# A gather ring that begins with three heads' v rows, and a quarter of the second group's v rows added by VectorE

### Which function is being tuned?

```python
def block(xt):                       # 128 tokens at a time, 8 heads, k = 16
    q = (xt @ w_q).reshape(TOKEN_BLOCK, PEER_HEADS, 2, PEER_HALF_DIM)
    sc = jnp.einsum('thcd,chnd->thcn', q, sub_keys, preferred_element_type=jnp.float32)
    top_s, top_i = lax.top_k(sc, k)
    cand_s = top_s[:, :, 0, :, None] + top_s[:, :, 1, None, :]
    cand_i = top_i[:, :, 0, :, None] * PEER_N_KEYS + top_i[:, :, 1, None, :]
    best_s, best_pos = lax.top_k(cand_s.reshape(TOKEN_BLOCK, PEER_HEADS, k * k), k)
    idx = jnp.take_along_axis(cand_i.reshape(TOKEN_BLOCK, PEER_HEADS, k * k), best_pos, axis=-1)
    g = jax.nn.softmax(best_s, axis=-1)
    pre = jnp.einsum('td,thkd->thk', xt, u[idx], preferred_element_type=jnp.float32)
    coef = (g * jax.nn.gelu(pre, approximate=False)).astype(v.dtype)
    return jnp.einsum('thk,thkd->td', coef, v[idx])
```

### Which lines change?

The late ring now begins with the v rows of three chunks (`LEAD`), and its buffers are used in the order early, keys, layer; the first 16 of them wait only for their own last users and not for the end of the dense part. After each late u chunk come up to two v chunks, as far as they trail by two (`LAG`). In group 1 (v chunks 16 to 31 of 32) VectorE takes every fourth row itself, and every second one in the last three chunks (`SHARED`), and adds it into the tile's input; the rest stay with TensorE. The pieces of routing between the four `combine` steps at the end of each group's attention are taken out; the group's own loop of pieces after them is 40 long in group 0, and in group 1 it runs until the early chunks are over, and 14 pieces more, and then weighs the first 16 chunks. ScalarE does the exponentials and the Gelu of these between two evacuations of the last tile.

```diff
+LEAD = 3
+LAG = 2
+SHARED = 3
...
-        gathered = early + [cut(late_at + n * D, D) for n in range((layer_end - late_at) // D)]
+        gathered = list(early)
+        FIRST_KEYS = len(gathered)
         gathered += [cut(keys_at + n * D, D) for n in range((2 * (first_at - keys_at)) // D)]
+        FIRST_LAYER = len(gathered)
+        gathered += [cut(late_at + n * D, D) for n in range((layer_end - late_at) // D)]
...
-        SEQ = [("u", k) for k in range(EARLY_CHUNKS)]
-        LATE_U = CHUNKS - EARLY_CHUNKS
-        v_next = 0
-        for m in range(LATE_U + 1):
-            upto = CHUNKS * (m + 1) // (LATE_U + 1)
-            SEQ += [("v", k) for k in range(v_next, upto)]
-            v_next = upto
-            if m < LATE_U:
-                SEQ.append(("u", EARLY_CHUNKS + m))
+        SEQ = [("u", k) for k in range(EARLY_CHUNKS)] + [("v", k) for k in range(LEAD)]
+        v_next = LEAD
+        for m in range(EARLY_CHUNKS, CHUNKS):
+            SEQ.append(("u", m))
+            for _ in range(2):
+                if v_next <= m - LAG:
+                    SEQ.append(("v", v_next))
+                    v_next += 1
+        SEQ += [("v", k) for k in range(v_next, CHUNKS)]
...
+        def on_vector(k, j):
+            return k >= EARLY_CHUNKS and j % (2 if k >= CHUNKS - SHARED else 4) == 1
...
-            return n % EARLY_BUFS if n < LATE else (n - LATE + EARLY_BUFS) % NB
+            return n % EARLY_BUFS if n < LATE else (n - LATE) % NB
...
-                if n == LATE:
+                if n == LATE + FIRST_KEYS:
+
+                    gp.wait_ge(s2_done[0], NA * G)
+                    gp.wait_ge(s2_done[1], NA * G)
+                    gp.wait_ge(pv2_done, NA * G)
+                if n == LATE + FIRST_LAYER:
 
                     gp.wait_ge(wo_done, 4 * NT)
                     gp.wait_ge(x2_added, 4 * NT)
                     gp.wait_ge(prep_evac, NP * NT)
...
+                    if n == 2 and g + 1 == G:
+                        for k in range(TG * H):
+                            exp_soft(k)
+                        for t in range(TG):
+                            gelu(H * t, H * t + H)
                     evac_prep(i, n)
...
+            def added(k):
+
+                t, c = divmod(k, H)
+                for j in range(TOPK):
+                    if not on_vector(k, j):
+                        continue
+                    n = place["v", k] + j
+                    s = c * TOPK + j
+                    dve.wait_ge(coef_done, k + 1)
+                    dve.wait_ge(landed[buf(n)], count_of[n])
+                    if v_at[k, j]:
+                        dve.wait_ge(vector_used, v_at[k, j])
+                    nc.vector.scalar_tensor_tensor(rows_of_tile(t), gathered[buf(n)][:], coef[:, t, s:s + 1],
+                                                   rows_of_tile(t), ALU.mult, ALU.add).then_inc(vector_used, 1)
...
                         yield from dots(k)
-                        for _ in range(2):
-                            if k_w < k:
-                                weigh(k_w)
-                                k_w += 1
-                    elif k % H == 1 and k > 1:
+                        while k_w <= (CHUNKS - 1 if k == CHUNKS - 1 else k - LAG):
+                            weigh(k_w)
+                            k_w += 1
+                        continue
+                    added(k)
+                    if k % H == 4 and k > H:
...
                 for n in range(4):
-                    side(5)
                     combine(i, n)
                 prep_norm(i)
-                side(6)
+                routed[i] = H
                 if g + 1 < G:
                     first_norm(g + 1)
-                    side(24)
-                routed[i] = H
+                    side(40)
+                else:
+                    while not early_over[0]:
+                        side(1)
+                    side(14)
+                    for k in range(TG * H):
+                        weigh(k)
```

More of the change, by code:

```diff
@@ L222, in build @@
         landed = [sem(f"gathered{i}") for i in range(NB)]
-        u_used = sem("u_used"); v_used = sem("v_used"); gelu_done = sem("gelu_done")
+        u_used = sem("u_used"); v_used = sem("v_used"); vector_used = sem("vector_used"); gelu_done = sem("gelu_done")
         coef_done = sem("coef_done"); diag_done = sem("diag_done"); acc_done = sem("acc_done")
@@ L425, in build @@
         CHUNKS = NT * H
-        SEQ = [("u", k) for k in range(EARLY_CHUNKS)]
-        LATE_U = CHUNKS - EARLY_CHUNKS
-        v_next = 0
-        for m in range(LATE_U + 1):
-            upto = CHUNKS * (m + 1) // (LATE_U + 1)
-            SEQ += [("v", k) for k in range(v_next, upto)]
-            v_next = upto
-            if m < LATE_U:
-                SEQ.append(("u", EARLY_CHUNKS + m))
+        SEQ = [("u", k) for k in range(EARLY_CHUNKS)] + [("v", k) for k in range(LEAD)]
[7 more added lines that the diff above has]
+        SEQ += [("v", k) for k in range(v_next, CHUNKS)]
+        assert sorted(SEQ) == sorted((kind, k) for kind in "uv" for k in range(CHUNKS))
         GATHERS = len(SEQ) * TOPK
@@ L437, in build @@
         place = {item: n * TOPK for n, item in enumerate(SEQ)}
+        def on_vector(k, j):
+            return k >= EARLY_CHUNKS and j % (2 if k >= CHUNKS - SHARED else 4) == 1
+        v_at, taken = {}, {False: 0, True: 0}
+        for k in range(CHUNKS):
+            for j in range(TOPK):
+                v_at[k, j] = taken[on_vector(k, j)]
+                taken[on_vector(k, j)] += 1
         def buf(n):
-            return n % EARLY_BUFS if n < LATE else (n - LATE + EARLY_BUFS) % NB
+            return n % EARLY_BUFS if n < LATE else (n - LATE) % NB
         turns, count_of, had, seen = [], {}, {}, {}
@@ L536, in _ @@
                     was, wk_, wj = gather_of(had[n])
-                    gp.wait_ge(u_used if was == "u" else v_used, TOPK * wk_ + wj + 1)
+                    if was == "u":
+                        gp.wait_ge(u_used, TOPK * wk_ + wj + 1)
+                    else:
+                        gp.wait_ge(vector_used if on_vector(wk_, wj) else v_used, v_at[wk_, wj] + 1)
                 table = a["peer_u_2" if kind == "u" else "peer_v_2"][0]
@@ L862, in second_attention, with exp_soft, gelu @@
                         first_norm(g + 1)
-                    evac_prep(i, n)
+                    if n == 2 and g + 1 == G:
[3 more added lines that the diff above has]
+                            gelu(H * t, H * t + H)
+                    evac_prep(i, n)
+            def exp_soft(k):
+                t, c = divmod(k, H)
+                cols = slice(c * TOPK, (c + 1) * TOPK)
+                act.wait_ge(soft_in, k + 1)
+                nc.scalar.activation(soft[:, t, cols], soft[:, t, cols], ACT.Exp,
+                                     accum_out=pstat[:, 0, k:k + 1]).then_inc(soft_exp, 1)
+            def gelu(k0, k1):
+                t = k0 // H
+                act.wait_ge(u_used, k1 * TOPK)
+                cols = slice((k0 % H) * TOPK, (k0 % H + k1 - k0) * TOPK)
+                nc.scalar.activation(coef[:, t, cols], coef[:, t, cols], ACT.Gelu).then_inc(gelu_done, k1 - k0)
             load_x(0)
@@ L875, in _ @@
                 second_attention(g)
-            def exp_soft(k):
-                t, c = divmod(k, H)
-                cols = slice(c * TOPK, (c + 1) * TOPK)
-                act.wait_ge(soft_in, k + 1)
-                nc.scalar.activation(soft[:, t, cols], soft[:, t, cols], ACT.Exp,
-                                     accum_out=pstat[:, 0, k:k + 1]).then_inc(soft_exp, 1)
-            def gelu(k0, k1):
-                t = k0 // H
-                act.wait_ge(u_used, k1 * TOPK)
-                cols = slice((k0 % H) * TOPK, (k0 % H + k1 - k0) * TOPK)
-                nc.scalar.activation(coef[:, t, cols], coef[:, t, cols], ACT.Gelu).then_inc(gelu_done, k1 - k0)
             def diagonals(k):
@@ L893, in diagonals @@
                 act.wait_ge(coef_done, k + 1)
-                for s in range(c * TOPK, (c + 1) * TOPK):
-                    n = H * TOPK * t + s
+                for j in range(TOPK):
+                    if on_vector(k, j):
+                        continue
+                    n, s = v_at[k, j], c * TOPK + j
                     if n >= 4:
@@ L899, in diagonals @@
                         .then_inc(diag_done, 1)
[L901 to L904, removed]
             k = TG * H
@@ L907, in _ @@
                 if kind == "v":
-                    if m == CHUNKS - 1:
-                        exp_soft(k)
-                        gelu(k, k + 1)
+                    if m == CHUNKS - LAG:
+                        exp_soft(CHUNKS - 1)
+                        gelu(CHUNKS - 1, CHUNKS)
                     diagonals(m)
@@ L945, in _ @@
             dense_over = [False]
+            early_over = [False]
             topped = [0]
@@ L1022, in weigh, with rows_of_tile @@
```

(46 more changed lines are left out.)

### What did one profiled run look like?

How to read it: one execution, slowest core, us unless ns; L and a number is a source line. 1 busy time by engine, 2 the same in 40 slices (tenths; PEclk the granted TensorE clock), 3 DMA queues, 4 the chain that set the end, 5 groups by cost and what they waited for, 6 DMA issues and landing times.

```text
span 2375.4 us, 21446 instructions
## 1 busy us (share of the span) xinstructions
PE 2063.2 (87%) x7292; PEld 1245.6 (52%) x7292; DVE 1170.0 (49%) x2970; ACT 534.7 (23%) x1314; POOL 1089.9 (46%) x1070
## 2 busy tenths in 40 slices
PE   6999999976699897987787689999899799999999
PEld 6767766574676665555565633434344344443444
DVE  0111134447688883679977454444444533333330
ACT  1011024321111110123331212222222222222222
POOL 2000000000334562556740177777777777777773
PEclk9899999697898988995698789999999899999999
DMA  5322334163776797897885399999999999999995
GB/s 159 107 89 89 124 112 177 36 217 140 267 287 220 260 344 274 289 395 254 271 293 184 128 409 410 409 410 409 410 409 409 410 409 407 409 410 409 408 407 222
DMA packets 209051, 681.92 MB, mean 287 GB/s; under 512 B 20144, under 2 KB 20144, under 8 KB 208944
## 3 DMA queue, kind: packets, MB, share of 16 engines
q0 software_dynamic: 148032, 537.87, 58.5%
q1 hardware_dynamic: 57968, 135.80, 15.8%
q10 hardware_dynamic: 2944, 6.89, 0.8%
HBM read 677.33 MB, written 3.15 MB: 286 GB/s over the span
## 4 chain that ended last, share of the span: by engine, by line
PE 62%; DMA 15%; DVE 13%; POOL 4%; issue 4%; ACT 2%; ACTq 0%; SPq 0%; DVEq 0%; PEldq 0%; POOLq 0%
PE ps L1461 61%; DMA sb_arena<-in_peer_v,sb_idx 8%; DMA sb_arena<-in_peer_u,sb_idx 4%; POOL sb_arena L540 4%; DVE sb_arena L1010 3%; DMA sb_wring<-in_w_out 1%; DMA sb_gains<-in_norm_g 1%; DVE sb_arena L1405 1%; DMA sb_wring<-in_w_up_attn 1%; DMA sb_wring<-in_w_in 1%; DVE sb_arena L987 1%; DVE sb_arena L996 0%; DVE sb_arena L992 0%; PE ps L1770 0%; DVE sb_arena L956 0%
## 5 line engine op out<-in xcount | busy, mean ns | idle before, releaser
L1461 PE MATMUL ps<-sb_arena 128*128 128x512 f32 (+6 forms) x3040 | 1143.1, 531 | 139.4 <-DMA sb_arena<-in_peer_v,sb_idx 96.2
L540 POOL DMA_INDIRECT sb_arena<-in_peer_u,sb_idx x512 | 579.2, 1131 | 977.7 <-DVE sb_idx L1000 502.0
L1461 PEld LDWEIGHTS ps<-sb_arena 128*128 128x128 f32 (+3 forms) x3040 | 554.9, 195 | 701.5 <-issue 653.5
L1010 DVE CUSTOM_DVE_ANT_0 sb_arena<-sb_arena 128x1024 f32<-128x1024 f32 x512 | 617.4, 1224 | 583.0 <-DMA sb_arena<-in_peer_u,sb_idx 569.7
L540 POOL DMA_INDIRECT sb_arena<-in_peer_v,sb_idx x512 | 498.4, 973 | 273.0 <-issue 135.0
L1461 PE MATMUL ps<-sb_arena,sb_wring 128*128 128x256 f32 (+2 forms) x2816 | 532.3, 351 | 33.0 <-issue 19.1
L1461 PEld LDWEIGHTS ps<-sb_arena,sb_wring 128*128 128x128 f32 x2816 | 466.5, 200 | 86.6 <-issue 24.4
L898 ACT ACTIVATE sb_arena<-sb_ident,sb_coef 128x128 f32<-128x128 f32 x512 | 203.0, 400 | 754.5 <-PE ps L1461 746.8
L1461 PE MATMUL ps<-sb_wring,sb_arena 128*128 128x512 f32 (+3 forms) x608 | 256.2, 579 | 33.3 <-DMA sb_wring<-in_w_out 11.5
L1461 PEld LDWEIGHTS ps<-sb_wring,sb_arena 128*128 128x128 f32 (+1 forms) x608 | 116.6, 195 | 163.1 <-issue 119.3
L1203 DVE TENSOR_REDUCE sb_stat<-ps 128x1 f32<-128x144 f32 (+3 forms) x32 | 16.2, 506 | 93.8 <-PE ps L1461 93.6
(11 more groups left out here) (219 smaller groups left out, 1068.8 us busy)
## 6 DMA issues: line engine op xcount, KB each, us to landing
sb_wring<-in_w_in SPq DMA_DIRECT2D x52, 1024.0 KB, 7.7
sb_wring<-in_peer_w_q SPq DMA_DIRECT2D x32, 1024.0 KB, 7.3
sb_wring<-in_w_o SPq DMA_DIRECT2D x16, 1024.0 KB, 7.0
sb_wring<-in_w_out SPq DMA_DIRECT2D x8, 1024.0 KB, 10.0
sb_arena<-in_peer_u,sb_idx POOLq DMA_INDIRECT x512, 9.6
sb_arena<-in_peer_v,sb_idx POOLq DMA_INDIRECT x512, 11.9
sb_arena<-in_x ACTq DMA_DIRECT2D x8, 512.0 KB, 7.8
sb_wring<-in_w_up_pool SPq DMA_DIRECT2D x4, 1024.0 KB, 7.3
```

Of the source, the lines that this page charges most:

```text
L540: nc.gpsimd.indirect_dma_start(gathered[buf(n)][:], None, table, bass.IndirectOffsetOnAxis(ap=idx[:, t, s:s + 1], axis=0))\
L1010: nc.vector.tensor_tensor_reduce(out=gathered[buf(n)][:], in0=gathered[buf(n)][:], in1=xn[:, t % TG, :], scale=1.0, scalar=0.0, op0=ALU.mu ...
L1461: return nc.tensor.matmul(o, l, r, start=start, stop=stop)
```

### How long did it take before?

| | before |
|---|---|
| median of 3 runs | 2375.72 us (2375.38 to 2379.17) |
| profiled execution, own time | 2377.2 us |
| span of its profile | 2375.4 us |
| mean granted TensorE clock | 0.909 of full |
| PE busy | 2063.2 us (87%) |
| DVE busy | 1170.0 us (49%) |
| POOL busy | 1089.9 us (46%) |
| ACT busy | 534.7 us (23%) |
| HBM read | 677.33 MB |

### Did it help?

Run time went down by 1.0%.

| | before | after |
|---|---|---|
| median | 2376.03 us (10 runs, 2367.51 to 2381.71) | 2351.75 us (10 runs, 2340.86 to 2364.47) |
| ratio after to before | | 0.9899, 95% interval 0.9875 to 0.9923 |
| span of the profiled execution | 2375.4 us | 2348.8 us |
| mean granted TensorE clock | 0.909 | 0.885 |
| PE / DVE / POOL busy | 2063.2 / 1170.0 / 1089.9 us | 1956.1 / 1262.6 / 1133.2 us |

The kernel became about 1% faster, 24 us; the prediction had 46 us. First the gathers of the late ring, which answer to the earlier trace rows: all instructions on the v table after the change, and the time from issue to landing of these.

The account below looks back on a forecast made before the run. From about 1354 us on the kernel was taken to be bound by the gathers. From 2375.7 us, 31 us ahead of them and 15 us behind them were taken off, giving 2330 us, range 2310 to 2352.

Parts of the forecast that it names:

- The remaining gathers keep their 1.286 us: Late ring after gather 71: gathers still issue every 1.286 us, so the 31 us gained before them are kept.
- The strongest way to the other side: At the 16 late u heads: VectorE's queue holds the ring up 3.4 us each, 54 us lost, 2384 us; slower 0.04.
- Ahead: Before and at the start of the late gathers: gather 71 issued near 1414 us against 1445 before, 31 us kept.
- the end of the dense part: Routing out from between the combines: 12 us off here, 12 in group 0; end near 1328 instead of 1352 us.
- The part on the ring: Ring of 23 buffers: first 48 v rows freed at 1.79 us each, so gather 71 comes 86 us after 1328.
- Early gathers: Before the dense part ends: sixteen buffers (6 early, 10 of keys) can be filled, worth 20 us.
- Behind: Kernel's end: with half the last three heads' rows moved, it comes about 3 us after the last landing; 15 us gained.
- ScalarE's early exponentials: Between ScalarE's evacuations: the exponentials put there may cost some us.

### Why the gain was half of what was predicted

The prediction was 2330 us (2310 to 2352) and the time 2351.75 us; the direction was right, the size was not. That the time still lies just inside the range is luck, as the loss came in a way that the prediction did not have. The main cause of the gain is that the kernel's end no longer waits for TensorE alone: half of the last three heads' v rows on VectorE gave 26.7 us. The new order, the earlier start and the moved routing gave 15.5 us together. The main cause of the shortfall is that VectorE's 52 additions in the heads before these made its dot products late, and the dots, run back to back, slowed GpSimd's gathers: 18.0 us were lost. "Lead" below means by how much earlier a gather of the late ring is issued than the one of the same number in the kernel before.

- *"The remaining gathers keep their 1.286 us" was the step that failed.* The 768 late rows were taken to be bound by the DMA at 409 GB/s all the way. Up to the 385th row that held: there the new order was 28.0 us ahead. From 1840 to 2025 us GpSimd issued 128 rows instead of 144 and the DMA fell to 371 GB/s; at the 529th row only 6.7 us of the lead were left. GpSimd waited for buffers only 2.4 us in all; its instruction took 1.62 us in the mean, and up to 1.98 us, beside back-to-back dots, and 0.94 us with VectorE quiet. With the additions kept to the last three heads the kernel took 2333.7 us; with all additions kept and the routing moved ahead of them it took 2334.6 us. Either takes back 17 to 18 us of the 22 us by which the forecast missed. The 4 to 5 us left are not pinned down; the lead ahead of this stretch, below, was smaller than forecast.
- *The strongest way to the other side named the right queue and the wrong victim.* It said that routing, dots and additions queue on VectorE and hold buffers, at each of the 16 late u heads. They did queue, but the buffers were free: nearly every gather followed the one before it after 0.30 us. The damage came through the length of GpSimd's instruction, most of it beside the dots of three heads: those that were routed after the additions had begun at 1810 us. The last of them was routed by 1970.6 us. It was 21 us of lead and not 54.
- *Ahead: 31 us of lead at the 71st gather were predicted, 24.3 were there, and 27 to 28 at the 65th and the 385th.* Of its parts the end of the dense part was mis-sized: 24 us were expected, half at each group, and the profiled run has 18.7, all from group 1. There TensorE's wait for the last norm fell by 13.9 us (18.50 to 4.58 us), near the 12 expected; the rest of the 18.7 us is not explained. Profiled executions of five kernels with the same dense part ended it between 1326.8 and 1345.9 us, and at the 385th row their leads were 17 to 28 us, so that one execution does not fix this term. In group 0 the norm came 10 us earlier (564.61 against 574.95 us) and nothing of it lasted: TensorE then stood idle 30 us instead of 18, and its next products started at 636.4 us against 635.0, 0.1 us after an evacuation by VectorE had ended in both. After the change that evacuation stood behind all the routing that had been moved, which ran on to 628.1 us, and six dots, to 635.01 us. Work moved from before a wait to behind it, on the engine that the next wait is for, gained nothing. The part on the ring was right: the 71st gather, put at 86 us after the end of the dense part, came 83.9 us after it.
- *Early gathers: their worth is open.* With the ring held until the dense part ends, the median of 2358.4 us does not stand clear of 2351.75. The profiled execution was 3.3 us behind at row 65 and 1.6 at the last row, but its dense part had happened to end 6.9 us sooner.
- *Behind: 15 us were predicted, 22.7 measured, and some 6 of these are luck.* That VectorE takes half of the rows of the last three heads works as said: the last row lands, one addition of 1.30 us follows, and the kernel ends 11.5 us after its last gather was issued instead of 34.2. With no sharing at all, 85.43 us of TensorE stand at the end and the kernel takes 2360.4 us; with sharing in the last three heads alone, 2333.7: 26.7 us. The landing was put 12 us after the issue, and took 5.8 us since GpSimd's slowness had left less in the queues. With sharing in the last three heads alone, and full queues, it took 11.5 us, and the kernel ended 17.2 us after its last gather: 17.0 us gained, close to the 15. So some 6 us of the lead lost in the middle came back at the end.
- *ScalarE's early exponentials cost little*: the stretch of 288 products that they stand beside went from 33.92 to 34.57 us.

The Trainium skill, GPSIMD Engine Reference, section 1 (Specifications), lists GpSimd's SBUF interfaces as shared with VectorE, with contention against VectorE instructions that have two SBUF inputs. By that rule dots that read a gathered row and the token tile, both in SBUF, get in the way of GpSimd; the trace agrees, with up to 1.98 us for a gather instruction beside back-to-back dots against 0.94 us with VectorE quiet.

### What carries over to other kernels?

When GpSimd issues a stream of gathers and VectorE works beside it on full-width pairs of SBUF tiles, look at the gaps between VectorE's instructions, not at its busy share: paced by landings it left room, back to back it did not. In a queue that waits in order, put work that waits for nothing ahead of work that waits for a landing; that alone was worth 17 us here. And share the last consumer's work only where it sets the end: 24 additions gave 26.7 us, and 52 more, ahead of the routing, took 18 away.

### What did the runs show of the hardware that was not expected?

- A gather instruction of GpSimd (128 indices, rows of 4 KB) took 0.94 us with VectorE quiet, mostly 0.96 to 0.98 beside dots of 1.23 us that started 1.28 us apart, and 1.62 us in the mean and up to 1.98 us beside the same dots 1.145 us apart. Between the two the dots start about 0.13 us further apart. Why that is enough was not tried.
- In the kernel before a gather of v landed 11.9 us after its issue in the median; in the changed kernel, where GpSimd fell behind, 6.7 us.
- TensorE's granted clock from 1840 to 2210 us was 0.91 to 0.96 of full (of 2.4 GHz) in the three kernels where it took nearly all v rows, and 0.78 to 0.87 in the three where a quarter had been moved away and it stood idle in between. The DMA stayed at 409 GB/s all the same with the routing moved ahead (0.87 and 0.80, 2334.6 us).
- The changed kernel spreads over 1% (2340.86 to 2364.47 us), the one that shares only the last heads over 0.13% in 4 runs. Why was not tried.
